# A reordered prologue of a hybrid decoder layer, with the gated unit ahead of the value slots and paired weight transfers

**Profiler page.** How to read it: one execution, slowest core, us unless ns; L and a number is a source line. 1 busy time by engine, 2 the same in 40 slices (tenths; PEclk the granted TensorE clock), 3 DMA queues, 4 the chain that set the end, 5 groups by cost and what they waited for, 6 DMA issues and landing times.

```text
span 626.7 us, 8769 instructions; the slowest of 8 cores (622.1 to 626.7 us)
## 1 busy us (share of the span) xinstructions
PE 447.6 (71%) x3824; PEld 228.9 (37%) x3824; DVE 164.7 (26%) x275; ACT 116.8 (19%) x206; POOL 109.4 (17%) x167
## 2 busy tenths in 40 slices
PE   3999989998796498766566666666656566566564
PEld 3899978797474253322121111221212100000000
DVE  4877769899760421000000000000000000000000
ACT  5836663343213332000000000000000100000000
POOL 4789988730000100000000000000000000000000
PEclk9999999799999598755555555555555855555557
DMA  8999999989799999999999999999999999999993
GB/s 226 337 328 317 329 317 315 339 272 316 234 320 332 342 340 340 329 345 340 337 343 341 339 331 343 340 345 341 336 334 344 339 341 343 323 343 339 346 343 151
DMA packets 31019, 203.04 MB, mean 324 GB/s; under 512 B 3671, under 2 KB 5176, under 8 KB 7556
## 3 DMA queue, kind: packets, MB, share of 16 engines
q1 hardware_dynamic: 29624, 201.29, 95.3%
q10 hardware_dynamic: 1356, 1.19, 0.6%
HBM read 201.61 MB, written 0.85 MB: 323 GB/s over the span
## 4 chain that ended last, share of the span: by engine, by line
DMA 64%; PE 12%; DVE 10%; POOL 7%; issue 3%; ACT 2%; SPq 1%; POOLq 0%; ACTq 0%; DVEq 0%
DMA ring<-stream 59%; PE ps L1320 11%; DMA bt<-bias_copies 3%; DVE low L967 2%; DVE part L967 2%; POOL tmp L474 2%; DMA ring<-ends 2%; POOL ang L474 2%; DVE up L1208 2%; DVE bu L967 1%; POOL pow_in L474 1%; DVE agg L1093 1%; DVE bu L1252 1%; POOL rows_f L474 1%; PE ps L1323 1%
## 5 line engine op out<-in xcount | busy, mean ns | idle before, releaser
L1320 PE MATMUL ps<-ring,h_t 128*32 128x256 f32 x1408 | 156.0, 595 | 85.3 <-DMA ring<-stream 84.6
L1320 PEld LDWEIGHTS ps<-ring,h_t 128*32 128x32 f32 x1408 | 52.1, 152 | 182.9 <-DMA ring<-stream 120.9
L1320 PE MATMUL ps<-ring,ff_t 128*32 128x512 f32 (+1 forms) x360 | 80.3, 987 | 52.4 <-DMA ring<-stream 52.4
L1320 PE MATMUL ps<-h_parts,w_hi 128*128 128x256 f32 x512 | 71.6, 291 | 10.7 <-ACT w_hi L673 10.7
L1320 PEld LDWEIGHTS ps<-h_parts,w_hi 128*128 128x128 f32 x512 | 66.3, 195 | 14.9 <-ACT w_hi L673 11.4
L967 DVE TENSOR_TENSOR ff<-ps,sg 128x128 f32<-128x128 f32 x11 | 3.2, 292 | 242.8 <-ACT sg L955 242.8
L967 DVE TENSOR_TENSOR low<-ring,w_hi 128x1024 fp32r<-128x1024 f32 x39 | 52.3, 1345 | 15.1 <-ACT w_hi L673 14.4
L1320 PEld LDWEIGHTS ps<-ring,ff_t 128*32 128x32 f32 x360 | 9.4, 137 | 122.9 <-DMA ring<-stream 90.5
L673 ACT ACTIVATE w_hi<-ring 128x1024 fp32r<-128x1024 f32 x40 | 41.4, 1052 | 35.2 <-PE ps L1320 32.1
L955 ACT ACTIVATE sg<-ps 128x128 f32<-128x128 f32 x11 | 3.1, 278 | 239.0 <-PE ps L1320 239.0
L1320 PE MATMUL ps<-h_parts,low 128*128 128x256 f32 x256 | 37.0, 288 | 3.1 <-DVE low L967 3.0
(11 more groups left out here) (217 smaller groups left out, 381.9 us busy)
## 6 DMA issues: line engine op xcount, KB each, us to landing
ring<-stream SPq DMA_DIRECT2D x183, 1024.0 KB, 32.8
ring<-ends SPq DMA_DIRECT2D x6, 512.0 KB, 12.1
xt<-xt SPq DMA_DIRECT2D x4, 512.0 KB, 9.0
b_sb<-b SPq DMA_DIRECT2D x4, 512.0 KB, 10.4
bias_copies<-bias_sb ACTq DMA_DIRECT2D x1, 576.0 KB, 17.9
c_sb<-c SPq DMA_DIRECT2D x1, 512.0 KB, 7.5
bt<-bias_copies ACTq DMA_DIRECT2D x4, 128.0 KB, 14.5
gate_w<-gatew SPq DMA_DIRECT2D x1, 384.0 KB, 10.9
```

The source lines that it names most:

```text
L1320: return nc.tensor.matmul(o, a, b, start=start, stop=stop)
```

**Starting point.**

- time, median of 3 runs: 634.1 us (632.68 to 635.58)
- the profiled execution's own time: 628.46 us
- its span, slowest of 8 cores (core 6): 626.7 us
- bytes moved by DMA, mean rate over the span: 203.04 MB, 324 GB/s
- busy: TensorE / VectorE / ScalarE / GpSimd: 447.6 / 164.7 / 116.8 / 109.4 us
- chain that ended last: share of the weight transfers (ring<-stream): 59%
- chain: readout's products start, after the states' last VectorE step: 162.92 us
- chain: last wait on the stream alone begins: 239.09 us
- weight stream transfers: 183 of 1024 KB, 32.8 us from issue to landing

**Reference program.**

```python
h = rms_norm(x, attn_norm)
u, q, kc, vc, ks, vs, kw, vw, gates = split(h @ w_in)   # u: 1024 columns, q: 1024, the others 256 each
bu = einsum('blgh,gph->blgp', u, bb)                     # 64 groups, 64 complex states each
states = associative_scan(bu); y = gelu(Re(C states) + d * u)
y_ssm = GLU(y @ w_glu + b_glu)                           # "gated unit"
y_nsa = sparse_attention(q, compress(kc), compress(vc), ks, vs, kw, vw, gates)
x = x + concat(y_ssm, y_nsa) @ w_out
x = x + (silu(rms_norm(x) @ w_gate) * (rms_norm(x) @ w_up)) @ w_down   # D_FF = 5632
out = rms_norm(x)
```

**Modification.** The stream's order is new (q earlier among the cmp slots, glu ahead of v 1, key 2, v 2), homes are freed at other points, and TensorE's, ScalarE's, VectorE's and GpSimd's programs are reordered to match. The spread of u is divided anew: ScalarE takes tiles 0 to 5, VectorE takes tiles 6 and 7 straight from PSUM with the normalisation multiplied in, and TensorE's gate product waits for that. VectorE, not GpSimd, makes the second of the four blocks of input weights. From ffn 24 on, two slots travel in one transfer of 2 MB, 16 KB for each partition, from a tensor without padding (the single slots lie at a pitch of 8.5 KB), through 9 pairs of homes; five homes are not used in that stage.

```diff
-STREAM += [("cmp", 0), ("cmp", 1), ("q", 0), ("q", 1), ("cmp", 2), ("q", 2), ("q", 3), ("cmp", 3), ("q", 4), ("q", 5)]
-STREAM += [("q", 6), ("q", 7), ("key", 0), ("key", 1), ("v", 0), ("v", 1), ("key", 2), ("v", 2)]
-STREAM += [("glu", n) for n in range(UT)] + [("key", 3), ("v", 3), ("w1", 0), ("w1", 1)] + [("out", n) for n in range(KT)]
+STREAM += [("cmp", 0), ("q", 0), ("q", 1), ("cmp", 1), ("q", 2), ("q", 3), ("cmp", 2), ("q", 4), ("q", 5), ("cmp", 3)]
+STREAM += [("q", 6), ("q", 7), ("key", 0), ("key", 1), ("v", 0)]
+STREAM += [("glu", n) for n in range(UT)] + [("v", 1), ("key", 2), ("v", 2), ("key", 3), ("v", 3), ("w1", 0), ("w1", 1)] + [("out", n) for n in range(KT)]
 STREAM += [("ffn", n) for n in range(8 * ROUNDS)] + [("down", n) for n in range(JT * ROUNDS)]
...
-LAST_TAKE = {0: place("u", 0), 2: place("cmp", 1), 3: place("glu", 7), 19: place("out", 15), 20: place("key", 3)}
-FREED = {("u", 3): [(8, None), (9, None)], ("u", 5): [(11, "x")], ("cmp", 1): [(10, "u")],
-         ("q", 3): [(12, "rows")], ("key", 0): [(20, "blocks")], ("key", 1): [(0, "weights")], ("key", 2): [(19, "rotation")], ("v", 0): [(14, ("input", 0))],
+LAST_TAKE = {0: place("u", 0), 2: place("u", 2), 3: place("glu", 7), 19: place("out", 15), 20: place("key", 3)}
+FREED = {("u", 3): [(8, None), (9, None)], ("u", 7): [(10, "u")], ("q", 0): [(11, "factors")],
+         ("q", 3): [(12, "rows")], ("q", 4): [(20, "blocks")], ("q", 6): [(0, "weights")], ("key", 2): [(19, "rotation")], ("v", 0): [(14, ("input", 0))],
          ("v", 1): [(15, ("input", 1))], ("v", 2): [(16, ("input", 2))],
          ("glu", 3): [(13, "y")],
          ("v", 3): [(17, ("input", 3)), (18, ("input", 3))],
          ("out", 7): [(3, "keys")], ("out", 11): [(2, "mixed")]}
 
+FIRST_PAIR = STREAM.index(("ffn", 24))
+PAIRS_OF_SLOTS = (SLOTS - FIRST_PAIR) // 2
+PAIR_HOMES = [(4, 5), (6, 7), (14, 15), (16, 17), (18, 9), (11, 10), (12, 0), (1, 2), (21, 22)]
+
 TAKES = [(b, None) for b in [*range(8), 21, 22]]
-for _i in range(SLOTS):
+for _i in range(FIRST_PAIR):
...
-            last_b, (_, before) = TAKES[SLOTS - 1]
-            slot_used(sp, before)
-            for n in range(2):
-                sp.dma_start(ring[last_b][:, half_slot * n:half_slot * (n + 1)], ends[4 + n]
-                             ).then_inc(slot_in[last_b] if n else last_half_in, 16)
+            for k in range(PAIRS_OF_SLOTS):
+                h = k % len(PAIR_HOMES)
+                if k < len(PAIR_HOMES):
+                    for b in PAIR_HOMES[h]:
+                        slot_used(sp, last_single(b))
+                else:
+                    slot_used(sp, FIRST_PAIR + 2 * (k - len(PAIR_HOMES)) + 1)
+                if k < PAIRS_OF_SLOTS - 1:
+                    sp.dma_start(doubled[h][:], doubles[k]).then_inc(pair_sem(k), 16)
+                else:
+
+                    sp.dma_start(doubled[h][:, 0], doubles[k, :, 0]).then_inc(pair_sem(k), 16)
+                    for n in range(2):
+                        sp.dma_start(doubled[h][:, 1, half_slot * n:half_slot * (n + 1)], ends[4 + n]
+                                     ).then_inc(last_half_in[n], 16)
...
inner_powers()
-            input_weights(1)
-            input_weights(2)
             pool.wait_ge(sum_ps, 1)
             pool.wait_ge(bias_out, 16)
-            pool.wait_ge(f_ps, 4)
             nc.gpsimd.memset(up[:, :, NCH:], 0.0).then_inc(zero_done, 1)
-
-            pool.wait_ge(cols_done, 1)
+            pool.wait_ge(first_wt_done, 2)
             for i in range(2):
                 step(nc.gpsimd.tensor_copy(rot[:, i, :, 0], cols[:, i, :]))
             step.wait()
@@ -645,6 +679,7 @@
             step.wait()
             nc.gpsimd.sem_inc(half_rot_done, 1)
 
+            input_weights(2)
             input_weights(3)
...
+            spread(3, 0, 3)
             hi(12)
+            spread(2, 0, 3)
             factors(1)
             hi(13)
+            spread(1, 0, 3)
             weights_block(0)
             hi(14)
+            spread(0, 0, 3)
             hi(15)
             factors(2)
+            act.wait_ge(proj_done, 6)
+            spread(3, 3, 6)
             hi(16)
+            spread(2, 3, 6)
             hi(17)
+            spread(1, 3, 6)
+            spread(0, 3, 6)
             factors(3)
...
-            weights_first(0)
+            weights_first(0, 0)
             lo(11)
-            weights_first(1)
+            weights_first(0, 1)
             keep(4)
+            weights_first(0, 2)
             lo(12)
-            weights_first(2)
+            weights_first(1, 0)
             lo(13)
+            weights_first(1, 1)
             keep(5)
+            weights_first(1, 2)
             lo(14)
+            lo(15)
             keep(6)
-            lo(15)
             lo(16)
             keep(7)
-            lo(17)
-            lo(18)
-            def spread(q, s, a, b):
-
-                return nc.vector.tensor_copy(up[32 * s:32 * s + 32, 4 * a + q:4 * b:4, 0:NCH],
-                                             u_t[32 * q:32 * q + 32, a:b, s:OLD:STEP])
-
-            dve.wait_ge(proj_done, UT)
+
+            dve.wait_ge(sum_ps, 1)
             dve.wait_ge(bias_ps, 1)
             dve.wait_ge(bias_out, 16)
-            dve.wait_ge(f_ps, 4)
-            for q in range(4):
-                spread(q, 0, 3, UT)
+            for s in range(STEP):
+                for q in range(4):
+                    part_ = slice(32 * q, 32 * q + 32)
+                    last = tt(up[32 * s:32 * s + 32, 24 + q::4, 0:NCH], ps[part_, 2:4, s:OLD:STEP],
+                              rstd[part_, s:OLD:STEP].unsqueeze(1).broadcast_to([32, 2, NCH]), ALU.mult)
+            last.then_inc(upd_done, 1)
+            lo(17)
+            dve.wait_ge(proj_done, UT)
+            tt(du[:], u_t[:, :, OLD:], d_col.unsqueeze(2).broadcast_to([P, UT, OWN]), ALU.mult).then_inc(du_done, 1)
+            lo(18)
+            last_rotations()
+            chunk_sum(0)
+            chunk_sum(1)
             lo(19)
-            for q in range(4):
-                spread(q, 1, 3, UT)
-            dve.wait_ge(zero_done, 1)
-            for q in range(4):
-                spread(q, 0, 0, 3)
-            for q in (0, 1):
-                last = spread(q, 1, 0, 3)
-            last.then_inc(upd_done, 1)
-            tt(du[:], u_t[:, :, OLD:], d_col.unsqueeze(2).broadcast_to([P, UT, OWN]), ALU.mult).then_inc(du_done, 1)
-            for m in range(8):
-                if m < 2 or m > 3:
+            lo(20)
+            lo(21)
+            for m in range(2, 8):
+                own_turned(m)
+                chunk_sum(m)
+                if m in (2, 3):
                     lo(20 + m)
-                if m >= 2:
-                    own_turned(m)
-                if m == 7:
-                    lo(28)
-                chunk_sum(m)
-                if m == 1:
-                    lo(22)
-                    last_rotations()
-                    lo(23)
-
-            lo(29)
+                if m > 5:
+                    lo(18 + m)
             old_state()
...
                 pe.wait_ge(xo_done, 1)
+                pe.wait_ge(upd_done, 1)
                 pe.wait_ge(proj_done, UT)
...
-            quarter("cmp", 1, 0)
-            queries(0)
-            queries(1)
-            quarter("cmp", 2, 0, (0,))
             gate()
             states(0)
             states(1)
-            quarter("cmp", 2, 0, (1,))
+            queries(0)
+            queries(1)
+            quarter("cmp", 1, 0)
+            states(2)
+            states(3)
             queries(2)
             queries(3)
-            states(2)
-            states(3)
-            quarter("cmp", 3, 0)
-            for n in range(4, 8):
-                queries(n)
+            quarter("cmp", 2, 0)
             states(4)
             states(5)
+            queries(4)
+            queries(5)
+            quarter("cmp", 3, 0, (0,))
+            states(6)
+            quarter("cmp", 3, 0, (1,))
+            states(7)
+            queries(6)
+            queries(7)
             turn_queries()
             quarter("key", 0, 2)
-            states(6)
-            states(7)
             quarter("key", 1, 2)
             v_tile(0)
+            readout()
+            for k in range(UT):
+                linear_unit(k)
             v_tile(1)
             quarter("key", 2, 2)
             v_tile(2)
-            readout()
-            for k in range(UT):
-                linear_unit(k)
             quarter("key", 3, 2)
...
-    rows = np.zeros((SLOTS - 3, P, PITCH), np.float32)
-    rows[:, :, 0:SLOT] = slots[2:-1]
-    return rows, np.concatenate([first, last])
+    rows = np.zeros((FIRST_PAIR - 2, P, PITCH), np.float32)
+    rows[:, :, 0:SLOT] = slots[2:FIRST_PAIR]
+    doubles = slots[FIRST_PAIR:].reshape(PAIRS_OF_SLOTS, 2, P, SLOT).transpose(0, 2, 1, 3)
+    return rows, doubles, np.concatenate([first, last])
```

More of the change, by code:

```diff
@@ L75 @@
 EARLY_LOWS = ()
-POOL_LOWS = (27,)
+POOL_LOWS = ()
 LO_ON_POOL = EARLY_LOWS + POOL_LOWS
```

(113 more changed lines are left out.)

53 lines of the change are left out of this document (22 added, 31 removed).

**Forecast.** The prediction took the weight stream to bound the kernel: 634.1 us less 6 of 8.8 us returned, with TensorE's wait hidden and the pairs counted as nothing, gave 628 us, range 618 to 639.

**After the run.** The edit cost 0.71% of the run time.

The changed kernel took 638.35 us (median of 10 runs, 635.71 to 644.11) against 633.67 us for the kernel before on the same chip: a ratio of 1.0071, 95% interval 1.0048 to 1.0093. It became 4.7 us slower; 628 us had been forecast. A second measurement on another chip gave 1.0079 (1.0052 to 1.0106). The profiled execution after has a span of 636.8 us (core 0); the one before, of 628.46 us, lies under all ten runs of the kernel before on this chip (632.68 to 635.58 us); so the two spans (10.1 us apart) overstate the difference, and the ratio is the measure.

The account below looks back on a forecast made before the run.

Parts of the forecast that it names:

- The stream bounds the kernel, and time lost at 130 to 170 us is on the path.: Weight stream at 340 GB/s from 270 to 400 us; the 8.8 us lost between 130 and 170 us are never recovered.
- 6 of the 8.8 us come back.: Between 130 and 170 us: freeing two homes at other points returns 6 of 8.8 us of lost stream.
- VectorE's path to the states becomes 10 to 15 us shorter.: VectorE ahead of the states: fewer splits and a smaller spread shorten its path by an estimated 10 to 15 us.
- TensorE waits some 5 us ahead of the gated unit.: TensorE ahead of the states: 18.8 us of cover moved away, some 5 us of waiting, hidden by the ring's landed slots.
- The pairs are worth nothing.: Feed-forward: paired transfers move the same bytes with DMA already at a 0.99 share, so counted as nothing.
- The way to the other side: Unpadded 16 KB rows stream 2% slower, or late attention fills the ring: 7 us lost, 638 us; chance of slower 0.21.
- the sum's silence on the stretch before 130 us: The forecast's sum, 634.1 - 6 = 628 us, has no term for the time before 130 us.
- the dip that the change was aimed at: Stream between 130 and 170 us: 291 and 240 GB/s against 340, priced at 8.8 us lost.

**Why the prediction was wrong.**

The main cause of the outcome: the new order of VectorE puts its spread of u, the last rotations and two chunk sums ahead of low parts that TensorE needs sooner. On the slowest core TensorE waits 3.3 us at 75 us and 5.3 us at 92 us, needs 5.6 us more for the products behind that, at half the clock, gives its homes back late, and the weight stream, which bounds the kernel, moves 2.15 MB less between 68 and 172 us (mean of the cores). Four cores have both holes; the other four have the first, and the half clock behind it, and end 3.3 us earlier in the mean. Moving one low part of 1.2 us, that of the second half of cmp 1 (half 19), ahead of the chunk sums took the kernel from 0.7 to 0.8% over the kernel before to 0.24% over it (0.07 to 0.40%); moving a second one, that of the second half of cmp 0 (half 17), into the spread as well took it to 0.09% (-0.09% to 0.26%). The mean rate of the cores from 100 to 130 us went with it: 333 GB/s before, 286 in the change, 317 and 329 with one and with both low parts moved. Not all of the 2.15 MB counts as time: the moved low parts gave back nothing before 100 us, and a home withheld for five slots in the kernel before cost 1.13 MB there and no time.

Point by point:

- *The stream bounds the kernel, and time lost at 130 to 170 us is on the path.* The first part agrees with the runs. The second is only half right: with a home withheld for five slots in the kernel before, the stream lost 1.13 MB before 100 us and the time did not move (1.0001). Our reading is that a loss counts where TensorE is late too, since the stream can't run further ahead of it than the ring reaches.
- *6 of the 8.8 us come back.* The waits named did go: those of SyncE for the blocks of input weights and the states fell from 5.2 and 4.2 us to 0.9 us and nothing. The size was off: between 130 and 172 us the mean rate of the cores rose from 279 to 298 GB/s, 0.80 MB or 2.4 us (290 GB/s in a second measurement on another chip). And even that rise doesn't show the mechanism: with one home withheld in the kernel before, both waits were still there and the same stretch ran at 300 GB/s, as a stream that has fallen behind catches up.
- *VectorE's path to the states becomes 10 to 15 us shorter.* Its last product of the states ended at 161.7 us and now ends at 156.3 us, 5.5 us sooner. (TensorE's readout started at 164.05 us before; the 162.92 us in the table of the time before are the start of the v slot's last products, just ahead of it.) The prediction counted the work that had been taken out of that path and left out that TensorE feeds it, and TensorE was late; that this is the whole difference is argued, not shown.
- *TensorE waits some 5 us ahead of the gated unit.* It waits 4.3 and 1.4 us, 5.6 us in all. This step was right.
- *The pairs are worth nothing.* They are worth 0.30% (0.14 to 0.46%): alone in the kernel before they gave 626.21 us for 627.66 us, the rate from 250 to 600 us being 342.0 GB/s, against 340.2 with single slots on the same chip. The whole change hid this.
- *The way to the other side* counted 7 us lost, either by rows of 16 KB that stream slower or by TensorE waiting for the states and for VectorE's spread, so that the attention comes late. Rows of 16 KB without padding did not stream slower; by the result just given they stream faster. The Trainium skill, DMA: Bandwidth & Descriptors, section "Latency and other measured facts", tells of HBM rows whose pitch is a large power of two (512 KiB and over) and advises padding or laying tiles out contiguously; the pairs' tensor is contiguous and ran at 342.0 GB/s, which is in line with that advice, though no run here has such a pitch to compare. The other thing named is near the true mechanism and not the same: TensorE waited not for the spread itself but for low parts that stood behind it, and behind the rotations and chunk sums, which the sentence doesn't name. The attention did come late (its output products started at 203.7 us, 189.3 before, on core 0), but from 172 to 250 us the stream still ran at 332 GB/s (335 in the second measurement, 335 before), so little was lost there. That the 638 us of that sentence and the 638.35 us measured agree is luck.

The step that failed is the sum's silence on the stretch before 130 us: TensorE's waits there were put at nothing, without a reason, and came to 8.5 us, and to 5.6 us more for the products at half the clock (core 0). The prediction went through the dip that the change was aimed at and took the rest of the timeline as given. Between 60 and 100 us TensorE had been busy 37.2 of 40 us and VectorE 29.6, with 20 to 60 us the tightest stretch of the kernel before (core 6), and it is just there that the change put 5.7 us of spread ahead of one low part and 15.5 us ahead of another. The diff shows the order; the same timeline that priced the dip would have priced this.

```profile
60.00:100.00 40.00, 37.16 (x505) 33.70 (x504) 29.57 (x39) 25.14 (x37) 37.37 (x42) 1.00 0.97 316
```

What the runs leave open: with both low parts early and the pairs' gain of 0.3% in it the kernel stands at 1.0009, so some 0.4% of the cost of the orders remains, and 1.2 MB are missing by 172 us. In the trace TensorE still has a hole at 76 to 84 us, and half the clock behind it on all eight cores: the gate waits 1.8 to 1.9 us for VectorE's part of the spread, and on six cores its last three products start another 1.7 to 3.8 us late, most likely for want of their instructions (see the last section). Covering it with half a slot of cmp 1 gave no gain (1.0022, 0.9991 to 1.0054), because that half waited for ScalarE. That this hole is the rest of the cost was argued and not shown. Joining the home of u two slots later made matters worse (1.0073): on three cores SyncE then stood 17.0 to 17.9 us at a home that TensorE gives back behind a hole of 5.0 to 5.5 us ahead of those three products, and on one of them the stream fell to 3 GB/s for 8 us; on the five without that hole SyncE stood 12.2 to 12.9 us, and 11.3 us with the home of u at its place. That shows what a late release does, and neither its share in the change nor that the order of asking made the hole.

**What to carry to other kernels.**

When one engine's order is changed, list for every operand that another engine needs at a fixed time (here the low parts) what now stands ahead of it, and add that up against the time at which it is needed; do so first in the stretch where both engines are busiest, not in the one the change is aimed at. Small preparatory pieces for the bottleneck's feeder go ahead of long work that nobody waits for yet: 1.2 us moved was worth 3 us. And try the parts of a large change alone: here one of them was a gain that the other hid.

**What the runs showed of the hardware.**

A hole of 5.3 us on TensorE cost about as much again (core 0): the granted clock stood at 0.50 (1.2 GHz) from 100 to 108 us, and three groups of products took 5.6 us more than at 2.4 GHz. The Trainium skill, TensorE: Matmul & The Clock Gate, Part 1, says that the throttled clock is the default and that "activity releases the throttle"; the windows of this case agree, 2.75 us of work in 8 us ahead of the fall.

A short hole was also stretched: after a burst of 125 gate products of 12 columns, of 128, TensorE stood for another 1.4 to 3.8 us that the profile puts down to issue alone (1.4 us with half 19 early, 3.8 us with halves 17 and 19 early, both on core 3); on core 0 of the change the states followed at once. With both halves early the DMA engines of core 3 were empty for 1.5 us of that time (GB/s in 40 slices of 0.25 us from 76 to 86 us):

```profile
GB/s 328 295 492 197 328 393 328 393 262 360 262 328 164 262 229 229 197 197 98 131 33 0 0 0 0 0 0 197 164 197 360 393 393 426 360 328 328 328 229 229
```

The view names nothing that TensorE waited for. The instruction queue of the profile has one transfer on that core shortly before (80.5 to 81.0 us, TensorE goes on at 83.41):

```profile
q8 instruction: 1, 0.02, 11.3%
```

The traces of the change and of the kernels made from it have 56 cores. On 28 of them the burst breaks, always behind 125 products, and TensorE always goes on 2.3 to 2.9 us after such a transfer; where the transfer came early enough for that the burst runs through. In the kernel before, the products of the states break on all eight cores behind the first 20, for 0.4 to 1.7 us, and go on 2.4 to 3.0 us after a transfer of that queue. So TensorE most likely waited for its own instructions; no run moved the transfer to prove it, and why it comes as late as 83.5 us on some cores is open.

Transfers of 2 MB with 16 KB for each partition kept the eight cores 0.5% faster (342.0 against 340.2 GB/s) than padded ones of 1 MB with 8 KB, although the DMA engines' busy share was 0.99 to 1.00 in both: a share at its top does not say that the rate is. In the same stage TensorE's granted clock rose from 0.55 to 0.64 and its busy time fell from 222 to 197 us (core 0). That its work comes in longer bursts may be the reason and was not shown. As the stream is the bound, the gain of 0.3% is read as the stream's and not TensorE's.
